# A Mamba-2 mixer whose input products become three fp32r passes, with z computed ahead of the chunks and x held in DRAM

### What does this kernel compute?

```python
def _mamba2_mixer(h, w_in, conv_w, conv_b, dt_bias, a_log, d_skip, norm_g, w_out):
    proj = h @ w_in
    z, xbc, dt = jnp.split(proj, [SSM_INNER, SSM_INNER + SSM_CONV_DIM], axis=-1)
    xbc = jax.nn.silu(_causal_depthwise_conv(xbc, conv_w, conv_b)).astype(jnp.float32)
    xs, bm, cm = jnp.split(xbc, [SSM_INNER, SSM_INNER + SSM_GROUPS * SSM_STATE], axis=-1)
    ...
    dt = jax.nn.softplus(dt.astype(jnp.float32) + dt_bias.astype(jnp.float32))
    a = -jnp.exp(a_log.astype(jnp.float32))
    y = lax.map(lambda args: _ssd_chunked(*args),
                (_pad_seq(xs * dt[..., None], s_pad), _pad_seq(dt * a, s_pad),
                 _pad_seq(bm, s_pad), _pad_seq(cm, s_pad)))[:, :s]
    y = (y + xs * d_skip.astype(jnp.float32)[:, None]).reshape(bsz, s, SSM_INNER)
    g = (y * jax.nn.silu(z.astype(jnp.float32))).reshape(bsz, s, SSM_GROUPS, SSM_INNER // SSM_GROUPS)
    g = g * lax.rsqrt(jnp.mean(g * g, axis=-1, keepdims=True) + NORM_EPS)
    g = g.reshape(bsz, s, SSM_INNER) * norm_g.astype(jnp.float32)
    return g.astype(h.dtype) @ w_out

def _ssd_chunked(x, a, bm, cm):            # one sequence of 1024, chunks of 256
    ...
    cb = jnp.einsum('clgn,csgn->gcls', cm, bm)
    y_diag = jnp.einsum('gcls,gecls,csgep->clgep', cb, decay, x)
    decay_states = jnp.exp(a_cs[..., -1:] - a_cs)
    states = jnp.einsum('clgn,gecl,clgep->cgepn', bm, decay_states, x)
    ...
    y_off = jnp.einsum('clgn,cgepn,gecl->clgep', cm, states, jnp.exp(a_cs))
    return (y_diag + y_off).reshape(s, SSM_HEADS, SSM_HEAD_DIM)

def reference(x, c, ...):
    for layer in range(DEPTH):             # 0: attention and convolution, 1: the Mamba-2 mixer
        ...
        h = _rmsnorm(x, norm_mix[layer]) * (1 + sc1) + sh1
        m = ...                            # _hybrid_mixer or _mamba2_mixer
        x = x + g1 * m
        h = _rmsnorm(x, norm_ffn[layer]) * (1 + sc2) + sh2
        f = _moe(...)                      # grouped top-2 of 16 experts
        x = x + g2 * f
    return x
```

### What does the change do?

The inner and z products of the mixer are computed from high and low parts in fp32r, in three passes (low by high, high by low, high by high). The high and low parts of hT are made once, at the start of the mixer; the high part takes the place of x in SBUF, so x is first stored to DRAM (`x_parked`). The weights of a group come as ten pieces of 128 columns (six inner, four z), each split into high by ScalarE and low by VectorE. The z pieces go through SiLU and are transposed in the piece stage, and are kept for all 8 token tiles. In a chunk, TensorE's order becomes: transposes of the chunk before, C B, inter-chunk, state and diagonal products, and then the output product of the chunk before. The output weights share their place with the high part of odd pieces, and are loaded when the last product of the ten is done. In the first three groups VectorE adds the output product to tiles of x that are loaded from DRAM and stored back; in the last group x is loaded back whole into SBUF in two halves. ScalarE then also sums the squares of x, which the next norm phase no longer computes.

The diff, cut to its core:

```diff
+        x_parked = nc.dram_tensor("x_parked", [SEQ, D], f32, kind="Internal").ap()
...
+            LO = 4096
+            hhi = nc.alloc_sbuf_tensor_at("ssm_h_high", [P, KD, SEQ], f32r, offset=x_base)[:, :, :]
+            hlo, _ = place("ssm_h_low", LO, (KD, SEQ), f32r)
...
+                    sp.dma_start(parked_t, x[:, :, :]).then_inc(parked, 16)
...
+                    act.wait_ge(parked, 16)
+                    for k in range(KD):
+                        nc.scalar.copy(hhi[:, k], hT[:, k]).then_inc(h_hi, 1)
...
+                    for k in range(KD):
+                        dve.wait_ge(h_hi, k + 1)
+                        v.tensor_tensor(hlo[:, k], hT[:, k], hhi[:, k].bitcast(f32), ALU.subtract)
...
+            NPC = CTG + GT
+            TURNS = [c for c in range(NPC) if c != GT + 1]
...
+            xr, at = view(at, (2, D))
...
+            zs, at = view(at, (NT, GW), ALL)
...
+            ow, at = view(at, (GT, D), ALL)
+            wh1, p_at = place("piece1_high", ow_at, (KD, P), f32r)
+            wl1, p_at = place("piece1_low", p_at, (KD, P), f32r)
+            wr1, at = view(at, (KD, P), ALL)
+            wr0, at = view(at, (KD, P), ALL)
+            wh0, at = place("piece0_high", at, (KD, P), f32r)
+            xd_at = at
+            wl0, at = place("piece0_low", at, (KD, P), f32r)
+            xdec, _ = view(xd_at, (TPC, GW), ALL)
+            wr, wh, wl = (wr0, wr1), (wh0, wh1), (wl0, wl1)
+            raw, at = view(at, (2, SEQ + SCONV), ALL)
...
+            inner = [raw[:, s_, SCONV - 1:SCONV - 1 + SEQ] for s_ in range(2)]
+            xdt, y = (inner[s_].rearrange("p (a n) -> p a n", n=GW) for s_ in range(2))
...
+            x_in, x_stored = [sem("x_tile0_loaded"), sem("x_tile1_loaded")], [sem("x_tile0_stored"), sem("x_tile1_stored")]
+            x_back, x_sq = [sem("x_back0"), sem("x_back1")], sem("x_squared")
...
+            def groups(eng, body):
+
+                with eng.Fori(0, LAST) as g:
+                    body(g, True)
+                body(LAST, False)
+
...
-                    with sp.Fori(0, SSM_G) as g:
-                        for c in range(CTG):
-                            sp.wait_ge(xw_used, g * CTG + c + 1)
-                            sp.dma_start(xw[:, c % 2], ins["ssm_xbc"][bass.ds(g * CTG + c, 1)].rearrange("c p n -> p (c n)")).then_inc(w_xbc[c % 2], 16)
-                            if c == 1:
-                                sp.wait_ge(z_used, (g + 1) * CPG)
-                                sp.dma_start(zw.rearrange("p k n -> p (k n)"), ins["ssm_z"][bass.ds(g, 1)].rearrange("c p n -> p (c n)")).then_inc(w_z, 16)
-                            if c == 2:
-                                sp.wait_ge(o_used, (g + 1) * 2 * CPG)
-                                sp.dma_start(ow.rearrange("p k n -> p (k n)"), ins["ssm_out"][bass.ds(g, 1)].rearrange("c p n -> p (c n)")).then_inc(w_o, 16)
-                        for c in range(NCH):
-                            sp.wait_ge(diff, (g * NCH + c + 1) * NBAT)
-                            sp.dma_start(rbc, acs_rows[bass.ds(g * HPG, HPG), c * CHUNK:(c + 1) * CHUNK].unsqueeze(0).to_broadcast([P, HPG, CHUNK])).then_inc(rb_loaded, 16)
+                    def load_piece(g, c):
+
+
+                        if type(g) is not int or g > 0 or c >= 2:
+                            sp.wait_ge(w_lo, g * NPC + c - 1)
+                        if c < CTG:
+                            sp.dma_start(wr[c % 2], ins["ssm_xbc"][bass.ds(g * CTG + c, 1)].rearrange("c p (k n) -> p (c k) n", n=P)).then_inc(w_loaded[c % 2], 16)
+                        else:
+                            z = c - CTG
+                            sp.dma_start(wr[c % 2], ins["ssm_z"][bass.ds(g, 1)].rearrange("c p (k n) -> p (c k) n", n=GW)[:, :, z * P:(z + 1) * P]).then_inc(w_loaded[c % 2], 16)
+
+                    def load_rbc(g, c):
+                        sp.wait_ge(diff, (g * NCH + c + 1) * NBAT)
+                        sp.dma_start(rbc, acs_rows[bass.ds(g * HPG, HPG), c * CHUNK:(c + 1) * CHUNK].unsqueeze(0).to_broadcast([P, HPG, CHUNK])).then_inc(rb_loaded, 16)
+
+                    def load_tile(g, t):
+
+                        sp.wait_ge(x_stored[t % 2], (g * (NT // 2) + t // 2) * 16 + 16)
+                        sp.dma_start(xr[:, t % 2], x_parked[t * P:(t + 1) * P, :]).then_inc(x_in[t % 2], 16)
+
+                    def store_tile(g, t):
+                        sp.wait_ge(o_out, (g * CPG + t + 1) * 2)
+                        sp.dma_start(x_parked[t * P:(t + 1) * P, :], xr[:, t % 2]).then_inc(x_stored[t % 2], 16)
+
+                    for s_ in range(2):
+                        sp.sem_inc(x_stored[s_], 16)
+                    load_piece(0, 0)
+                    load_piece(0, 1)
+
+                    def group(g, more):
+                        load_rbc(g, 0)
+                        for c in range(2, NPC):
+                            load_piece(g, c)
+                        if more:
+                            load_piece(g + 1, 0)
+                            load_piece(g + 1, 1)
+                        sp.wait_ge(w_used, (g + 1) * NPC)
+                        sp.dma_start(ow.rearrange("p k n -> p (k n)"), ins["ssm_out"][bass.ds(g, 1)].rearrange("c p n -> p (c n)")).then_inc(w_o, 16)
+                        if more:
+                            load_tile(g, 0)
+                            load_tile(g, 1)
+                        else:
+                            for s_ in range(2):
+                                sp.wait_ge(x_stored[s_], (LAST * (NT // 2) + 1) * 16)
+                            for h in range(2):
+                                sp.dma_start(x[:, h * 4:h * 4 + 4, :], parked_t[:, h * 4:h * 4 + 4]).then_inc(x_back[h], 16)
+                        for c in range(1, NCH + 2):
+                            if c < NCH:
+                                load_rbc(g, c)
+                            if more and c > 1:
+                                for a in range(TPC):
+                                    t = (c - 2) * TPC + a
+                                    store_tile(g, t)
+                                    if t + 2 < NT:
+                                        load_tile(g, t + 2)
+
+                    groups(sp, group)
...
-                    def conv_product(g, c):
-
-                        w = xw[:, c % 2].rearrange("p (k n) -> p k n", n=P)
-                        pe.wait_ge(w_xbc[c % 2], g * (CTG // 2 * 16) + 16 * (c // 2 + 1))
+
+                    def piece_product(g, c):
+
+                        s_ = c % 2
+                        pe.wait_ge(w_lo, g * NPC + c + 1)
                         if c >= 2:
-                            pe.wait_ge(raw_out, g * CTG + c - 1)
+                            pe.wait_ge(raw_out, g * NPC + c - 1)
                         for h in range(2):
                             for k in range(KD):
-                                last = nc.tensor.matmul(ps[:, (c % 2) * 2 + h], w[:, k], hT[:, k, h * HALF:(h + 1) * HALF], start=(k == 0), stop=(k == KD - 1))
-                        last.then_inc(xw_used, 1)
+                                n_ = slice(h * HALF, (h + 1) * HALF)
+                                last = three_passes(ps[:, s_ * 2 + h], wh[s_][:, k], wl[s_][:, k], hhi[:, k, n_], hlo[:, k, n_], k == 0, k == KD - 1)
+                        last.then_inc(w_used, 1)
...
+                        def piece_turn(c):
...
-                        for c in range(1, CTG):
-                            conv_product(g, c)
-                            if c <= GT + 1:
-                                conv_turn(c - 1)
-
-                        def z_product(c, a):
-
-                            t = c * TPC + a
-                            if t == 0:
-                                pe.wait_ge(w_z, g * 16 + 16)
-                                pe.wait_ge(raw_out, g * CTG + CTG)
-                            if t >= TPC:
-                                pe.wait_ge(z_out, g * CPG + t - TPC + 1)
-                            for k in range(KD):
-                                if k == KD - 2 and c and a == TPC - 1:
-                                    for a_ in range(TPC):
-                                        out_turn(c - 1, a_)
-                                last = nc.tensor.matmul(ps[:, 1 + a], hT[:, k, t * P:(t + 1) * P], zw[:, k], start=(k == 0), stop=(k == KD - 1))
-                            last.then_inc(z_used, 1)
+                        for c in range(1, NPC):
+                            piece_product(g, c)
+                            if c - 1 in TURNS:
+                                piece_turn(c - 1)
+                        piece_turn(NPC - 1)
...
-                                pe.wait_ge(cv_ready, g * CTG + CTG)
-                                pe.wait_ge(raw_out, g * CTG + CTG)
+                                pe.wait_ge(raw_out, g * NPC + NPC)
...
+                                elif type(g) is not int:
+                                    pe.wait_ge(o_read, g * CPG * 2)
```

(216 more changed lines are left out.)

70 lines of the change are left out of this document (29 added, 41 removed).

### What does the profiler show before the change?

How to read it: one execution, slowest core, us unless ns; L and a number is a source line. 1 busy time by engine, 2 the same in 40 slices (tenths; PEclk the granted TensorE clock), 3 DMA queues, 4 the chain that set the end, 5 groups by cost and what they waited for, 6 DMA issues and landing times. The chain is left out here.

```text
span 3131.2 us, 39247 instructions
## 1 busy us (share of the span) xinstructions
PE 2594.7 (83%) x12942; PEld 1877.8 (60%) x12943; DVE 1728.5 (55%) x1877; ACT 1183.3 (38%) x1546; POOL 945.0 (30%) x736
## 2 busy tenths in 40 slices
PE   2599838889589889946999999999999859988872
PEld 1379726657378788835455445445455448887772
DVE  6488865545575665552345345345345453556676
ACT  0421133341365554532134144144133333555663
POOL 0132059963032222230044044044035001232333
PEclk9899969999699999965999999999999879999996
DMA  9411013350475666550211211111111043557676
GB/s 396 152 40 44 10 37 107 119 178 30 175 281 209 239 263 241 201 215 19 93 27 54 67 27 54 47 39 50 55 37 27 34 179 137 214 197 298 262 291 226
DMA packets 96046, 420.66 MB, mean 134 GB/s; under 512 B 10560, under 2 KB 27456, under 8 KB 67808
## 3 DMA queue, kind: packets, MB, share of 16 engines
q1 hardware_dynamic: 77088, 343.17, 30.4%
q0 software_dynamic: 18880, 76.55, 6.8%
HBM read 379.19 MB, written 48.89 MB: 137 GB/s over the span
## 5 line engine op out<-in xcount | busy, mean ns | idle before, releaser
L194 PE MATMUL ps<-w_low,x_high 128*128 128x256 f32 x1504 | 439.2, 292 | 18.9 <-DVE x_low L835 17.9
L195 PE MATMUL ps<-w_high,x_low 128*128 128x256 f32 x1504 | 429.2, 285 | 0.0
L196 PE MATMUL ps<-w_high,x_high 128*128 128x256 f32 x1504 | 428.7, 285 | 0.0
L825 DVE TENSOR_TENSOR w_low<-w_raw,w_high 128x2048 fp32r<-128x2048 f32 x160 | 407.8, 2576 | 26.0 <-ACT w_high L771 24.3
L771 ACT CAST w_high<-w_raw 128x2048 fp32r<-128x2048 f32 x184 | 347.9, 1907 | 128.5 <-DMA w_raw<-in_experts 127.6
L1879 PE MATMUL ps<-work 128*128 128x512 f32 x768 | 335.5, 595 | 13.0 <-DMA work<-in_ssm_xbc 9.4
L2018 POOL TENSOR_SCALAR work<-work,small 128x256 f32<-128x256 f32 x128 | 167.2, 1306 | 496.9 <-DMA work<-acs_rows 264.3
L194 PEld LDWEIGHTS ps<-w_low,x_high 128*128 128x128 f32 x1504 | 291.8, 194 | 36.7 <-issue 31.4
L195 PEld LDWEIGHTS ps<-w_high,x_low 128*128 128x128 f32 x1504 | 292.2, 194 | 0.4
L196 PEld LDWEIGHTS ps<-w_high,x_high 128*128 128x128 f32 x1504 | 292.0, 194 | 0.0
L1879 PEld LDWEIGHTS ps<-work 128*128 128x128 f32 x768 | 144.8, 191 | 189.4 <-issue 179.6
(11 more groups left out here) (401 smaller groups left out, 5202.4 us busy)
## 6 DMA issues: line engine op xcount, KB each, us to landing
w_raw<-in_experts SPq DMA_DIRECT2D x192, 1024.0 KB, 6.1
work<-in_ada_w SPq DMA_DIRECT2D x6, 4096.0 KB, 18.8
work<-in_ada_w SPq DMA_DIRECT2D x96, 256.0 KB, 2.7
yrows<-work POOLq DMA_DIRECT2D x47, 512.0 KB, 3.0
work<-acs_rows SPq DMA_DIRECT2D x16, 1024.0 KB, 8.6
work<-in_ssm_xbc SPq DMA_DIRECT2D x24, 512.0 KB, 3.6
work<-in_hy_in SPq DMA_DIRECT2D x10, 1024.0 KB, 4.8
hrows<-work SPq DMA_DIRECT2D x4, 2048.0 KB, 6.9
```

What stands on the lines that cost most here:

```text
L194: nc.tensor.matmul(out_, lh, rl, start=start, stop=False)
L195: nc.tensor.matmul(out_, ll, rh, start=False, stop=False)
L196: return nc.tensor.matmul(out_, lh, rh, start=False, stop=stop)
L825: nc.vector.tensor_tensor(wlo[:, q], raw[:, slot[q]], whi[:, q].bitcast(f32), ALU.subtract).then_inc(lo_done, 1)
```

### What were the times without the change?

| | |
|---|---|
| time, median of 3 runs | 3141.37 us (3130.53 to 3143.41) |
| time of the profiled execution | 3132.95 us |
| its span | 3131.2 us |
| mean granted TensorE clock | 0.928 of full speed |
| TensorE busy | 2594.7 us (83%) |
| VectorE busy | 1728.5 us (55%) |
| ScalarE busy | 1183.3 us (38%) |
| GpSimd busy | 945.0 us (30%) |
| three passes for the experts (128x256 each), three rows of 1504 | 439.2, 429.2, 428.7 us |
| inner products of the mixer, plain fp32, 768 records | 335.5 us |
| output products of the mixer, 512 records | 235.0 us |
| z products of the mixer, 512 records | 225.4 us |

### What happened to the run time?

New time over old: 1.0102, so slower.

The changed kernel took 3168.33 us (median; 3166.51 to 3175.41), the kernel before 3138.47 us. The ratio is 1.0102, with a 95% interval of 1.0074 to 1.013: some 30 us slower. The forecast was 3155 us, slower as the likeliest case, with a range from 3085 to 3200.

What follows compares the result with a forecast made beforehand. TensorE was taken to bound the kernel before; its 25 us per group are given back in the chunks. Perhaps 5 us per group and 14 in the last, less 6 at the norm, were put at about +20: 3155 us, range 3085 to 3200.

Steps and rivals of the forecast that it cites:

- TensorE bounds the kernel before, and three passes cost 0.68 us where a plain fp32 matmul costs 0.859: In a group, TensorE is busy 237.05 of 242.3 us; the cheaper products of the pieces save it 29 us.
- Without z in them, the chunks fall to the pace of GpSimd's exponents and their load: a period of about 26 us, some more with a denser VectorE: In the chunks, 17.8 us of exponents after 8.1 us waiting for the load, against 24 us of TensorE work.
- Chunk 1's load stands behind the output weights and two tiles of x, so GpSimd starts about 20 us after the last piece: At the start of chunk 1: output weights 7.9 us, two tiles of x some 4, the load itself 8.8.
- Nine pieces take 106 us, the rest of a group about 132 us, and perhaps 5 more for a slower GpSimd and a lower clock: Within a group: nine pieces of 11.8 us, a total of 241 to 242 us, and perhaps 5 us more.
- At the border between two groups TensorE waits 3 us, as the weights must wait for the output product: Between groups: 3 us per group for weights that wait for the output product.
- The entry of the mixer: The stage before the mixer's groups; the prediction gave no term for it.
- The last group waits some 14 us more behind the reload of x: In the last group: some 14 us more waiting behind the reload of x.
- The norm behind it returns 6 us: In the norm behind the last group: 6 us less.
- The sum is about +20 us: Over the whole kernel: about 20 us slower, predicted as 3155 us; slower had a chance of 0.44.
- The way to a faster kernel that the prediction named: In chunks 1 to 3: loads overlap, 12 to 15 us per group stay saved; faster by over 0.5%: 0.34.

### Why was the prediction right, and which of its steps missed?

The main cause of the outcome: the cheaper products save their full 110 us, but the order that they are bought with costs 142. With plain fp32 in the new order the kernel took 3278.39 us, with the three passes 3168.33, and before the change 3136 to 3138. Of the 142 us, 55 come from three places in the order of the DMAs: with three DMAs moved in the program, and nothing else, the changed kernel took 3113.74 us, 0.7% under the kernel before. The other 87 are not taken apart by a run. The profiled executions of the kernel before and of the plain fp32 variant show of what kind the whole is: TensorE is idle for 75.4 us more (611.9 against 536.5), and busy for 71.5 more (2666.2 against 2594.7). Of the latter, 17 are the added transposes (37.5 against 20.7 us) and 26 the diagonal products, the same in number but at 0.31 us each instead of 0.27; the granted clock over the mixer was 0.89 instead of 0.95.

- *TensorE bounds the kernel before, and three passes cost 0.68 us where a plain fp32 matmul costs 0.859.* Right. In the changed kernel the last of three passes starts at 1790.22 and the next such one at 1790.90, and the variant with one plain fp32 product in place of each three passes took 110 us more, where 640 products x 0.172 us (0.859 less 3 x 0.229, the spacing over a whole piece) are 110.

- *Without z in them, the chunks fall to the pace of GpSimd's exponents and their load: a period of about 26 us, some more with a denser VectorE.* Right, with 28 us. The exponents of chunks 1, 2 and 3 start at 1896.89, 1925.31 and 1953.54 us, 28.4 and 28.2 us apart, with 8.67 and 10.25 us of waiting for the load of 1 MB each time. With the loads of chunks 1 to 3 left out, the chunks came 24.8 us apart and the kernel took 3123.51 us. So these loads are 45 us of the time, and TensorE's own work, 24.3 us of each 24.8, sets the floor that remains.

- *Chunk 1's load stands behind the output weights and two tiles of x, so GpSimd starts about 20 us after the last piece.* Right, measured 17.2 us (1896.89 against the end of the piece products at 1879.71). With that one load issued ahead of the others the kernel took 3137.31 us, 31 less. The Trainium skill has the rule for it: in "DMA: Bandwidth & Descriptors", section "Queues, rings and completion order", the descriptors of one issuing engine's row are consumed in ring order on each of the 16 DMA engines. The trace agrees: the load took 15.6 us to land behind 3 MB of other loads, and its fastest landing was 8.0 us.

- *Nine pieces take 106 us, the rest of a group about 132 us, and perhaps 5 more for a slower GpSimd and a lower clock.* Right for the second group: 106.8 us (1772.91 to 1879.71) and 136.8 us (to 2016.47).

- *At the border between two groups TensorE waits 3 us, as the weights must wait for the output product.* This step failed, by 13 us at two of the three borders. It counted only the casts, and put the jump back to the start of VectorE's loop at nothing. Measured were 15.70 and 16.68 us of TensorE standing still, since VectorE didn't start the low part of piece 1 until 12.97 and 13.95 us after its last addition. The semaphore for it had its value at 1759.74 us, and the low part began at 1771.63.

  In between VectorE jumps back to the start of its loop, and the wait is for the code there. The trace records the branch at 1758.77, one instruction on registers at 1762.29, which waits for no semaphore, and then the low part; and each of the two begins 1.5 us after the end of one of two packets of 8 KB on a queue for code (1760.50 and 1769.85 us, of 0.31 us each). The second border has the same two steps, 1.5 us behind packets at 2019.77 and 2030.11. At the third border, where the last group is code of its own, the branch isn't taken, there is no such packet, and the gap in VectorE was 0.21 us. That the packets are VectorE's is read from their times, as the trace doesn't name their engine.

  In the kernel before the same jump left VectorE idle for 5.95 us, with one packet before it went on, unnoticed since TensorE had a piece to multiply. What makes the new gap twice as long is the second fetch: its packet came 9.35 us behind the first while the broadcast of 1 MB for chunk 0 was under way, and 2.7 us behind it in the variant in which that load is issued three pieces later; there the gap was 6.25 us and the kernel took 3154.84. It is not any busy moment that does this: in the gap of the kernel before the DMA engines were busier (share 0.79, with the 2 MB of output weights under way) than in that of the changed kernel (0.71). Why the broadcast holds up the fetch more stays open.

  The Trainium skill states in "Runtime: NRT & Kernel Launch", section "Instruction fetch mechanics", that a taken branch to a page of code which isn't resident makes the engine fetch that page by DMA before it goes on. The trace agrees: the packets and the gaps stand at VectorE's taken branches and are missing where the branch isn't taken. A jump alone is not enough for a gap: GpSimd took its own branch at 1758.76 and went on at 1759.02.

- *The entry of the mixer.* The prediction left it out of the sum, and it cost 10.1 us. The store of 4 MB of x stood in the queue ahead of the small dt weights, and TensorE waited 13.56 us for them instead of 3.26. With the weights loaded ahead of the store the kernel took 3159.74 us, and the entry 58.0 us instead of 69.2.

- *The last group waits some 14 us more behind the reload of x.* Too large, and so this step failed as well. There GpSimd began chunk 1 at 2410.41, 23.4 us after the last piece product at 2387.03, 6 us later than in the second group; and the group had no tiles of x to load and store between its chunks. From the last piece product to the last output product it took 126.3 us, against 125.6 in the second group without the next group's piece.

- *The norm behind it returns 6 us.* About right, 5.1 us.

- *The sum is about +20 us.* Not by its own terms: no change in the groups as such, four times 5 us, 14 for the reload and 6 back are +28.

So the mechanism in the chunks was right, and the closeness of the number is in part luck. By stages the changed kernel's profile has +10 us at the entry, +20 in the four groups and -5 behind them, 25 in all. The two borders alone are 26 us that the prediction didn't have, and the entry 10; without the long borders the four groups would have been some 6 us shorter than before, where the prediction had them some 34 us longer, 14 of it for the reload. The missing terms and those that were too large nearly cancel. The way to a faster kernel that the prediction named, that the chunks run at TensorE's pace and the time is 3085 us, did not occur; the kernel with the loads left out shows that even then the time would have been 3123.51 us, since the two long borders (26 us) and the entry (10) stay.

### What carries over to other kernels?

When independent work is taken out of a loop that was bound by one engine, the next chain around that loop becomes the period: add up that chain (here 18 us of exponents and a load of 8 to 10 us with one buffer) before counting the saving. Read a change of buffers as a change of the DMA queue's order as well: here a broadcast and the small dt weights stood behind larger transfers that nothing needed so soon, and a third load fell on the moment of a jump; moving the three was worth 55 us. At a jump back to the start of a long loop leave the critical engine work to do, as the kernel before did, and look at which load is under way at that moment: moving the broadcast away from it halved the gap.

### What did the runs show of the hardware?

- VectorE's jump back to the start of its long loop body left it idle for 5.95 us in the kernel before, with a load of 2 MB under way, for 6.25 us in the variant with the broadcast issued later, and for 12.97 and 13.95 us in the changed kernel, with that broadcast of 1 MB under way. In all runs with the broadcast in its old place the gaps at the two jumps were 12.97 to 13.95 us, in the two runs with it later 6.22 to 6.25. Packets of 8 KB with code moved in each of these gaps; the second of them came 9.35 to 10.34 us behind the first at the ten jumps with the broadcast under way, and 2.53 to 2.68 us at the four without it. The kernel before, at a jump:

```profile
1747.21 0.69 DVE L2140 TENSOR_TENSOR x<-x,work 128x512 f32<-128x512 f32 x1
...
1753.86 0.81 DVE L2120 TENSOR_SCALAR work<-work,mix 128x1024 f32<-128x1024 f32 x1 [5.95 <-issue]
```

and the changed kernel, at the border without one:

```profile
2276.50 0.69 DVE L2245 TENSOR_TENSOR work<-work 128x512 f32<-128x512 f32 x1
...
2277.40 1.23 DVE L2192 TENSOR_TENSOR piece_low<-work,piece_high 128x1024 fp32r<-128x1024 f32 x1 [0.21 <-DVE work L2245]
```

- After TensorE's gap of 15.70 us it ran at its lower clock (1.2 GHz) for the first passes: the granted clock was 0.50 from 1772.91 to 1776.5 us, and 0.96 from 1777 to 1786. The passes were spaced 0.43 us and then 0.23, and the piece behind the gap took 13.40 us (1772.91 to 1786.31), the next 11.15. The clock had fallen in the gap: it was 0.52 from 1760 to 1772.9 us, in which TensorE did nothing, and 0.61 from 2016 to 2034 us, which is almost all gap.
